# Scan decays from spread running sums, x convolved at its slab's end, B, C and z opened on high parts

## The chip, the cores and the metric

The kernel runs on one core of a Trainium2 chip. Its metric is the device time of one execution in microseconds (us). The time before is the median of three runs. Beside it stands one profiled execution, from which all rows below come.

## What is computed

One layer of a hybrid encoder for 256 tokens of width 2048. Its Mamba-2 (SSD) branch is what the change touches. Cut to that:

```python
xbc = silu(causal_depthwise_conv(xbc, conv_w, conv_b))      # x (4096), B (8 x 128), C (8 x 128)
dt = softplus(dt_raw + dt_bias); a = -exp(A_log)            # one decay rate for each of 64 heads
ad = dt * a; a_cs = cumsum(ad)                              # running sums of log decays
decay = exp(where(tril, a_cs[l] - a_cs[s], -inf))
y_diag = (C B^T * decay) @ (x * dt)
y = y_diag + y_off + x * D_skip                             # y_off: what comes from earlier chunks
yg = y * silu(z); yg = yg * rsqrt(mean(yg * yg) + EPS)      # mean over each of the 8 groups
y_ssd = (yg * norm_w) @ w_out
```

The kernel takes the 256 tokens as two blocks of 128 (b = 0, 1) and 64 heads as 8 groups of 8. For each group and block it needs the matrix of decays between each pair of tokens of a block for 8 heads, so 2 x 8 matrices of 128 x 128.

## The kernel before, in words

The kernel is one program with a queue written by hand for each engine. TensorE is `pe`, ScalarE is `act`, VectorE is `dve`, GpSimd is `pool`, and `sp_` only issues loads. Semaphores join them. The stages are setup, low, att, mla, ssd, g0, so, mix, h2, wq and all. The scan (ssd) lies between about 477 and 1026 us of the span.

**Units of weights.** All large products go by units of 1 MB of weights. SP loads a unit into one of four `raw` buffers (L582) when the low part of the unit four earlier has been made. ScalarE copies it, rounded, to `whi` (`hi`, L1154), of which there are two: it waits for TensorE to be done with the unit two earlier. VectorE makes the rest, `wlo` = raw - whi (`lo`, L1609). TensorE takes three products of a unit: activations high and low with `whi`, then activations high with `wlo`. In `channel_unit` these are L730, L731 and L736, in `token_unit` L705, L706 and L711. A unit whose `early` is set, or whose first input block k0 is over 0, starts its first two products when the high part is there, and waits for the low part only ahead of the third. Other units wait for the low part at the start.

**A group of the scan** is ten units (u to u+9): four of x (u to u+3), one of B (u+4), one of C (u+5), four of z (u+6 to u+9). TensorE's order in `ssd_pair` (L932) is this. Four x units; after the first of them the column sum of a modulation slab (L801), after the third `turn_y`, the transposes of the group before (L995), and the products of log decays k = 0, 1 (L943); after the fourth those of k = 2, 3. Then B, C and the first z unit, the transposes of x (L970), the second z unit, the three products of B and C (L977), the last two z units, and the 16 products of the decays with x and one more (L986, L988), which raise `y_done`.

**The decays before.** Four pieces k of 4 heads for one block each. GpSimd writes `rad` (L2350), upper triangle times log decay; TensorE multiplies by the strictly lower triangle into a bank of PSUM (L943); ScalarE takes the exponential into `mt` (L1367); VectorE multiplies by C B^T (L1968).

**VectorE's order in a group** (`ssd_pair`, L1919): quarter 0 of the modulation slab (`ada2`, L1656 and L1658: two loads of two row blocks each, four operations), `lo(u+4)`, quarter 1 of the slab, `lo(u+5)`, the four convolutions of x (L1936, L1943), `lo(u+6)`, the convolution of B, `lo(u+7)`, that of C, `lo(u+8)`, `lo(u+9)`, C B^T out of PSUM and the four products with decays, quarter 2, `lo(u+10)`, quarter 3, `lo(u+11)`; then, once `y_done` is raised, the sum of y (L1978 to L1984), `lo(u+12)`, the product with silu(z) (L1988), `lo(u+13)`, a row of the slab (L1780), and the norm (L1626, L1993), which raises `ytok_ready` for `turn_y`. `lo(u+12)` and `lo(u+13)` belong to the third and fourth x unit of the next group. They need `hi` of the same unit, so they follow the end of the first and second x unit on TensorE.

**GpSimd's order in a group** (L2338 on): `ada2` quarter 0, `rad` for k = 0, 1, `ada2` quarter 1, `rad` for k = 2, 3, quarter 2, then x times dt (L2359), times the decay to the end (L2362), times D_skip (L2365), then quarter 3. `ada2` (L2322) issues the two loads of a quarter. In the scan there are two buffers for them, so each load waits until VectorE is done with the load two earlier: the loads of quarter 1 wait for VectorE's work on quarter 0.

**ScalarE's order in a group** (L1359): `hi(u+4)`, the stores of the y turned by TensorE (`store_y`, L1354), two exponentials, the bias row of the slab, `hi(u+5)`, two exponentials, `hi(u+6)`, silu of x (L1385), `hi(u+7)`, silu of B and C, `hi(u+8)`, x by token, `hi(u+9)` and so on to `hi(u+13)`, then squares and root for the norm.

Ahead of the scan, in mla, TensorE makes two running sums (L917, L918), and ScalarE takes their exponentials (L1339, L1340).

## Time and profile before

| | before |
|---|---|
| median of three runs | 2717.84 us (2716.92 to 2720.22) |
| time of the profiled execution | 2719.44 us |
| its span | 2717.5 us |
| TensorE busy in the span | 2375.8 us, 87% |
| VectorE busy | 2045.8 us, 75% |
| ScalarE busy | 1022.8 us, 38% |
| GpSimd busy | 880.2 us, 32% |
| DMA, mean | 301 GB/s |

The span is what the profile shows from its first to its last instruction; the time of the execution lies 1.9 us above it. The timeline gives each instruction with start and length; matmuls overlap in it, so that the step from one start to the next is what one costs (0.12 us for a product of 256 columns), and its length is not. A busy share near 100% on one engine in a stretch does not say that it sets the pace: which wait ends last does.

### The profile page before, as it was taken

The numbers are of one execution on the slowest core, as the hardware profiler recorded it, in microseconds if no ns is written. First come the engines' busy times: TensorE is split into PE (matmuls) and PEld (weight loads), VectorE is DVE, ScalarE is ACT, GpSimd is POOL, SyncE is SP. The second block draws the span as 40 slices with busy tenths as digits, with TensorE's granted clock in tenths as the row PEclk, the third lists the DMA queues.
The fourth block names the chain that finished last, engine by engine and source line by source line (L and its number), as shares of the span: only waits on it lengthen the run. The fifth ranks groups of instructions, "written<-read, shape, count | busy, mean of one in ns | idle before, by whom it ended". The sixth has DMA issues, their size and how long they took to land.

```text
span 2717.5 us, 37673 instructions
## 1 busy us (share of the span) xinstructions
PE 2375.8 (87%) x14404; PEld 1979.5 (73%) x14404; DVE 2045.8 (75%) x2501; ACT 1022.8 (38%) x1449; POOL 880.2 (32%) x745
## 2 busy tenths in 40 slices
PE   4799999999999999999969967666667699999994
PEld 3689999888888889999859866666567664444441
DVE  6876789788888885444576899999999786665577
ACT  4255443344444444433343323227677750000000
POOL 0000011222222220000001466656666554444354
PEclk9799999999999999999989988888777799999998
DMA  9766679566666665555646899999999779999997
GB/s 398 303 222 227 217 250 337 206 216 213 214 215 217 217 217 172 186 186 185 255 180 242 346 420 419 419 415 391 401 412 398 328 274 413 413 413 414 414 412 259
DMA packets 143724, 817.89 MB, mean 301 GB/s; under 512 B 16552, under 2 KB 19232, under 8 KB 69328
## 3 DMA queue, kind: packets, MB, share of 16 engines
q0 software_dynamic: 93200, 477.21, 44.8%
q1 hardware_dynamic: 48480, 335.95, 33.5%
q10 hardware_dynamic: 1888, 2.59, 0.3%
q8 instruction: 106, 1.74, 0.3%
q14 instruction: 50, 0.41, 0.0%
HBM read 811.46 MB, written 4.23 MB: 300 GB/s over the span
## 4 chain that ended last, share of the span: by engine, by line
PE 66%; DVE 23%; DMA 4%; ACT 3%; issue 3%; ACTq 0%; POOL 0%; DVEq 0%; POOLq 0%
PE aux L1135 15%; DVE rrow L2139 11%; PE ps L730 10%; PE ps L731 9%; PE ps L736 9%; PE ps L705 4%; PE ps L706 4%; PE ps L711 4%; DVE rrow_first L2139 2%; DMA ada_in<-in_p_ada 1%; PE aux L986 1%; DMA rrow<-in_peer_u,acc 1%; DMA vden<-in_p_vd 1%; PE aux L943 1%; PE aux L1099 1%
## 5 line engine op out<-in xcount | busy, mean ns | idle before, releaser
L1609 DVE TENSOR_TENSOR wlo<-raw,whi 128x2048 fp32r<-128x2048 f32 x216 | 496.5, 2299 | 313.7 <-ACT whi L1154 307.6
L1154 ACT ACTIVATE whi<-raw 128x2048 fp32r<-128x2048 f32 x216 | 412.5, 1911 | 705.6 <-PE ps L736 517.4
L2229 DVE SCALAR_TENSOR_TENSOR ps<-vrow,acc,ps 128x1024 f32<-128x1024 f32 x235 | 302.6, 1288 | 175.8 <-DMA vrow<-in_p_vg,acc 159.1
L2408 POOL DMA_INDIRECT rrow<-in_peer_u,acc x218 | 351.2, 1611 | 210.2 <-DVE dots L2139 111.3
L730 PE MATMUL ps<-h_hi,whi 128*128 128x256 f32 x1552 | 389.3, 291 | 1.8 <-DVE h_lo L2070 1.3
L2139 DVE CUSTOM_DVE_ANT_0 rrow<-rrow,h 128x2048 f32<-128x2048 f32 x170 | 379.8, 2288 | 13.0 <-DMA rrow<-in_peer_u,acc 12.6
L731 PE MATMUL ps<-h_lo,whi 128*128 128x256 f32 x1552 | 376.9, 283 | 0.0
L2408 POOL DMA_INDIRECT vrow<-in_p_vg,acc x256 | 250.7, 979 | 255.1 <-DVE ps L2229 180.0
L730 PEld LDWEIGHTS ps<-h_hi,whi 128*128 128x128 f32 x1552 | 297.9, 192 | 17.2 <-issue 14.2
L731 PEld LDWEIGHTS ps<-h_lo,whi 128*128 128x128 f32 x1552 | 298.1, 192 | 5.7 <-issue 5.7
L2322 POOL DMA_DIRECT2D ada_in<-in_p_ada x128 | 69.4, 542 | 671.8 <-DVEq L1774 537.6
L1077 PE MATMUL aux<-hT,rT 128*128 128x128 f32 x1792 | 232.3, 292 | 47.3 <-ACT rT L1503 47.3
L1077 PEld LDWEIGHTS aux<-hT,rT 128*128 128x128 f32 x1792 | 225.6, 208 | 55.7 <-issue 42.0
L1135 PE MATMUL aux<-vden,wt 128*128 128x512 f32 x512 | 241.7, 595 | 0.0
L1658 DVE SCALAR_TENSOR_TENSOR acc<-ada_in,csil,acc 128x512 f32<-128x512 f32 x240 | 185.4, 773 | 39.8 <-DMA ada_in<-in_p_ada 28.1
L736 PE MATMUL ps<-h_hi,wlo 128*128 128x256 f32 x1552 | 202.1, 283 | 0.0
L736 PEld LDWEIGHTS ps<-h_hi,wlo 128*128 128x128 f32 x1552 | 193.3, 192 | 0.0
L1169 ACT ACTIVATE st<-st,con 128x2 f32<-128x2 f32 (+1 forms) x18 | 5.2, 294 | 499.2 <-DVE st L1636 498.9
L1135 PEld LDWEIGHTS aux<-vden,wt 128*128 128x128 f32 x512 | 97.9, 191 | 123.4 <-issue 123.4
L1503 ACT ACTIVATE rT<-ps 128x1024 f32<-128x1024 f32 x112 | 111.2, 1021 | 180.6 <-PE ps L1067 180.4
L1067 PE MATMUL ps<-con,rrow 128*128 128x128 f32 x768 | 136.4, 353 | 44.9 <-DMA rrow<-in_peer_u,acc 43.9
L1099 PE MATMUL aux<-oh 128*128 128x128 f32 x512 | 86.9, 331 | 94.1 <-ACT oh L1549 90.3
(358 smaller groups left out, 4349.5 us busy)
## 6 DMA issues: line engine op xcount, KB each, us to landing
raw<-in_p_in SPq DMA_DIRECT2D x104, 1024.0 KB, 4.9
ada_in<-in_p_ada POOLq DMA_DIRECT2D x128, 512.0 KB, 5.2
vden<-in_p_vd SPq DMA_DIRECT2D x64, 1024.0 KB, 8.0
ada_in<-in_p_ada SPq DMA_DIRECT2D x32, 1024.0 KB, 9.7
raw<-in_p_so SPq DMA_DIRECT2D x32, 1024.0 KB, 4.8
raw<-in_p_mo SPq DMA_DIRECT2D x16, 1024.0 KB, 7.3
raw<-in_p_bc SPq DMA_DIRECT2D x16, 1024.0 KB, 6.6
raw<-in_p_mix SPq DMA_DIRECT2D x16, 1024.0 KB, 4.9
```

The lines of the kernel that those rows point to most:

```text
L730: mm(o, wh, x_hi[:, k, :], start=(k == 0 and first), stop=False, skip_group_check=True)
L731: mm(o, wh, x_lo[:, k, :], start=False, stop=False, skip_group_check=True)
L736: last = mm(o, lo[:, kc, c:c + width], x_hi[:, k, :], start=False, stop=(k == klast), skip_group_check=True)
L1067: last = nc.tensor.transpose(ps[:, half, t // 4, (t % 4) * P:(t % 4) * P + P], row_tile(r)[:, c:c + P], ident)
L1077: last = mm(aux[:, 3, j * P:j * P + P], rT[:, kc, :], hT[b][:, kc, :], start=(kc == 0), stop=(kc == DC - 1), skip_group_check=True)
L1135: last = mm(aux[:, 2 * b + n, :], wt_column(b, 2 * u + q), vden[:, u % 4, q, n * W:n * W + W], start=(u == 0 and q == 0), stop=(u == NVU - ...
L1154: F(whi[:, n % 2, :, 0:cols_], raw[:, n % 4, :, 0:cols_], ACT.Copy).then_inc(hi_ready, 1)
L1609: V.tensor_tensor(wlo[:, n % 2, :, 0:cols_], raw[:, n % 4, :, 0:cols_], whi[:, n % 2, :, 0:cols_].bitcast(F32), ALU.subtract).then_inc(lo_ ...
L1658: last = V.scalar_tensor_tensor(acc_, tile[:, kc, :], csil[:, k:k + 1], acc_, ALU.mult, ALU.add)
L2139: last = V.tensor_tensor_reduce(row, row, h2[:, group // PEER_HEADS, :], 1.0, 0.0, ALU.mult, ALU.add, dots[:, group % 2, e:e + 1])
L2229: last = V.scalar_tensor_tensor(o, row, w, o, ALU.mult, ALU.add)
L2408: return G.indirect_dma_start(out=dst, out_offset=None, in_=table, in_offset=bass.IndirectOffsetOnAxis(ap=eid_all[:, r:r + 1], axis=0))
```

## The change

The decays. In mla TensorE makes the running sums of log decays for both blocks in two layouts, by token (kept over `adt`, now also called `cum`) and by head (`cumT`, 64 x 256). ScalarE writes `cumT` to DRAM (`cum_rows`) with 8 DMAs. In each group GpSimd issues one transfer that spreads the group's row of 2048 values over all 128 partitions straight into `mt`, once the group before has raised `y_done`; then it subtracts the sum by token and takes the minimum with 0, piece by piece, and ScalarE takes the exponential in place. `rad`, its products on TensorE and the semaphore `diff_done` go. What lies below the diagonal is no longer zero in `mt`; it is multiplied by the masked C B^T.

The order. On VectorE the convolutions of x stand ahead of `lo(u+5)`, those of B ahead of `lo(u+6)`, those of C ahead of `lo(u+7)`. B, C and the first z unit are `early`; ahead of the z unit TensorE waits for the convolutions of x. `turn_y` comes after the fourth x unit. ScalarE does `store_y` and all four exponentials after `hi(u+5)`. GpSimd's loop over i is unrolled.

```diff
--- before.py
+++ after.py
@@ -162,6 +162,7 @@
         dskip = sm("dskip", [P, HEADS])
         dtv = sm("dtv", [P, BLK, HEADS])
         adt = sm("adt", [P, BLK, HEADS])
+        cum = adt
         toend = sm("toend", [P, HEADS])
         fromst = sm("fromst", [P, HEADS])
         cos2 = sm("cos2", [P, BLK, ROPE])
@@ -253,7 +254,7 @@
         xend = at("xend", 172 * KB, [P, W])
         zs = at("zs", 174 * KB, [P, BLK, W])
         yg = at("yg", 178 * KB, [P, BLK, W])
-        rad = at("rad", 182 * KB, [P, 2, 4, P])
+        cumT = at("cumT", 150 * KB, [HEADS, SEQ])
         mt = at("mt", 186 * KB, [P, BLK, HG, P])
         cbm = at("cbm", 194 * KB, [P, 3, P])
         yjunk = at("yjunk", 196 * KB, [P, W])
@@ -468,10 +469,11 @@
         xt_ready = sem("xt_ready")
         xdt_ready = sem("xdt_ready")
         xskip_ready = sem("xskip_ready")
-        rad_ready = sem("rad_ready")
+        diff_ready = sem("diff_ready")
+        cum_stored, cum_before = c_in, 16
         cb_done = sem("cb_done")
         cb_read = sem("cb_read")
-        diff_done = sem("diff_done")
+        decay_in = sem("decay_in")
         decay_exp = sem("decay_exp")
         mt_ready = sem("mt_ready")
         y_done = sem("y_done")
@@ -550,6 +552,7 @@
 
         ada_rows = nc.dram_tensor("ada_rows", (1, ADA_ALL * W), F32, kind="Internal").ap()
         x1_kept = nc.dram_tensor("x1_kept", (SEQ, D), F32, kind="Internal").ap()
+        cum_rows = nc.dram_tensor("cum_rows", (GROUPS, BLK * HG * P), F32, kind="Internal").ap()
 
         order = ["setup", "low", "att", "mla", "ssd", "g0", "so", "mix", "h2", "wq", "all"]
         upto = order.index(stop)
@@ -743,7 +746,6 @@
 
 
             pe.sem_inc(pe_used, 2)
-            pe.sem_inc(diff_done, 2)
             pe.sem_inc(acc_summed, 2)
 
 
@@ -915,7 +917,10 @@
                 pe.wait_ge(adt_ready, 1)
                 pe.wait_ge(o_read, 4)
                 mm(aux[:, 2, 0:HEADS], strict, adt[:, 0, :], start=True, stop=True)
-                mm(aux[:, 2, HEADS:2 * HEADS], upper, adt[:, 1, :], start=True, stop=True).then_inc(cum_ready, 1)
+                for b in range(BLK):
+                    mm(aux[:, 2, (b + 1) * HEADS:(b + 2) * HEADS], upper, adt[:, b, :], start=True, stop=True)
+                    last = mm(aux[0:HEADS, 3, b * P:b * P + P], adt[:, b, :], upper, start=True, stop=True)
+                last.then_inc(cum_ready, 1)
                 pe.wait_ge(row_ready, ADA_MLA + 1)
                 for s in range(4):
                     for q in range(4):
@@ -934,33 +939,20 @@
                         u, bx, bb = 10 * g, 1 - g, g
                         grp = i * 2 + g
 
-                        def log_decays(ks):
-
-                            for k in ks:
-                                pe.wait_ge(rad_ready, grp * 4 + (k + 1))
-                                if k >= 2:
-                                    pe.wait_ge(decay_exp, grp * 4 + (k - 1))
-                                mm(aux[:, 3 - k % 2, :], strict, rad[:, k % 2, :, :].rearrange("p h l -> p (h l)"),
-                                   start=True, stop=True).then_inc(diff_done, 1)
-
                         for q in range(4):
                             channel_unit(U_SSD, u + q, i, N_SSD, h_hi, h_lo, 4 * q, DC - 1, slab_tiles(bx))
                             if q == 0 and grp:
 
                                 sum_slab(aux[:, 2, :], 1 - g, grp - 1 + ADA_SSD)
-                            if q == 2:
-
-                                pe.wait_ge(row_ready, grp + (ADA_SSD + 1))
-                                if not (first and g == 0):
-                                    turn_y(grp)
-                                log_decays((0, 1))
-                            if q == 3:
-                                log_decays((2, 3))
+                        if grp:
+                            turn_y(grp)
+                            pe.wait_ge(z_silu, grp)
                         for k in range(2):
                             channel_unit(U_SSD, u + 4 + k, i, N_SSD, h_hi, h_lo, 0, DC - 1,
-                                         [(ps[:, bb, k, 0:SEQ], 0, True)], kcs=DC)
+                                         [(ps[:, bb, k, 0:SEQ], 0, True)], kcs=DC, early=True)
                         zout = [ps[:, bx, b, :] for b in range(BLK)]
-                        token_unit(U_SSD, u + 6, i, N_SSD, h_hi, h_lo, 0, DC - 1, zout)
+                        pe.wait_ge(conv_done, grp * 6 + 4)
+                        token_unit(U_SSD, u + 6, i, N_SSD, h_hi, h_lo, 0, DC - 1, zout, early=True)
 
                         pe.wait_ge(silu_done, grp * 5 + 4)
                         if not (first and g == 0):
@@ -972,7 +964,7 @@
                         token_unit(U_SSD, u + 7, i, N_SSD, h_hi, h_lo, 4, DC - 1, zout)
 
                         pe.wait_ge(silu_done, grp * 5 + 5)
-                        pe.wait_ge(decay_exp, grp * 4 + 4)
+                        pe.wait_ge(row_ready, grp + (ADA_SSD + 1))
                         for k, (s, l) in enumerate(((0, 0), (1, 1), (0, 1))):
                             last = mm(aux[:, 2, k * P:k * P + P], bcT[:, 0, s * P:s * P + P],
                                       bcT[:, 1, l * P:l * P + P], start=True, stop=True)
@@ -1337,7 +1329,14 @@
                     F(oT_hi[:, 4 * q:4 * q + 4, :], oT[:, 4 * q:4 * q + 4, :], ACT.Copy).then_inc(o_hi_ready, 1)
                 act.wait_ge(cum_ready, 1)
                 F(toend[:, :], aux[:, 2, 0:HEADS], ACT.Exp)
-                F(fromst[:, :], aux[:, 2, HEADS:2 * HEADS], ACT.Exp).then_inc(decay_ready, 1)
+                F(fromst[:, :], aux[:, 2, 2 * HEADS:3 * HEADS], ACT.Exp)
+                F(cum[:, :, :].rearrange("p b h -> p (b h)"), aux[:, 2, HEADS:3 * HEADS], ACT.Copy)
+                F(cumT[:, :], aux[0:HEADS, 3, 0:SEQ], ACT.Copy).then_inc(decay_ready, 1)
+                act.wait_ge(decay_ready, 1)
+                for g in range(GROUPS):
+                    nc.scalar.dma_start(cum_rows[g:g + 1, :].rearrange("a (b j l) -> (a j) b l", b=BLK, j=HG),
+                                        cumT[g * HG:(g + 1) * HG, :].rearrange("j (b l) -> j b l", b=BLK))\
+                        .then_inc(cum_stored, 16)
                 for s in range(4):
                     for q in range(4):
                         hi(U_MLA, 4 * s + q + 2, 0, 0)
@@ -1363,9 +1362,9 @@
 
                         def decays(ks):
                             for k in ks:
-                                act.wait_ge(diff_done, grp * 4 + (k + 3))
-                                F(mt[:, k // 2, 4 * (k % 2):4 * (k % 2) + 4, :].rearrange("p h l -> p (h l)"),
-                                  aux[:, 3 - k % 2, :], ACT.Exp).then_inc(decay_exp, 1)
+                                act.wait_ge(diff_ready, grp * 4 + (k + 1))
+                                m = mt[:, k // 2, 4 * (k % 2):4 * (k % 2) + 4, :]
+                                F(m, m, ACT.Exp).then_inc(decay_exp, 1)
 
                         for k in (2, 3, 4):
 
@@ -1373,12 +1372,11 @@
                                 hi(U_SSD, u + k, i, N_SSD)
                             if k == 3 and not (first and g == 0):
                                 ada2_store(grp + ADA_SSD - 1)
+                        ada2_bias(grp + ADA_SSD)
+                        hi(U_SSD, u + 5, i, N_SSD)
                         if not (first and g == 0):
                             store_y(grp, grp * 4 - 4)
-                        decays((0, 1))
-                        ada2_bias(grp + ADA_SSD)
-                        hi(U_SSD, u + 5, i, N_SSD)
-                        decays((2, 3))
+                        decays((0, 1, 2, 3))
                         hi(U_SSD, u + 6, i, N_SSD)
                         for t in range(4):
                             act.wait_ge(conv_done, grp * 6 + (t + 1))
@@ -1927,7 +1925,6 @@
                         ada2(slab, 0, True, g)
                         lo(U_SSD, u + 4, i, N_SSD)
                         ada2(slab, 1, True, g)
-                        lo(U_SSD, u + 5, i, N_SSD)
 
                         def conv(tiles):
 
@@ -1948,12 +1945,13 @@
                         slab_done(U_SSD, u + 3, i, N_SSD)
                         conv([(xc[:, t, :], ps[:, 1 - g, t // 2, (t % 2) * SEQ:(t % 2) * SEQ + SEQ],
                                i * 8 + (4 * g + t)) for t in range(4)])
-                        lo(U_SSD, u + 6, i, N_SSD)
+                        lo(U_SSD, u + 5, i, N_SSD)
                         slab_done(U_SSD, u + 4, i, N_SSD)
                         conv([(bcT[:, 0, :], ps[:, g, 0, 0:SEQ], i * 2 + (32 + g))])
-                        lo(U_SSD, u + 7, i, N_SSD)
+                        lo(U_SSD, u + 6, i, N_SSD)
                         slab_done(U_SSD, u + 5, i, N_SSD)
                         conv([(bcT[:, 1, :], ps[:, g, 1, 0:SEQ], i * 2 + (40 + g))])
+                        lo(U_SSD, u + 7, i, N_SSD)
                         lo(U_SSD, u + 8, i, N_SSD)
                         lo(U_SSD, u + 9, i, N_SSD)
 
@@ -2333,23 +2331,29 @@
 
                 pool.wait_ge(ada2_used, 4 + 8 * ADA_SSD)
                 pool.wait_ge(decay_ready, 1)
+                pool.wait_ge(cum_stored, cum_before + 16 * GROUPS)
                 pool.wait_ge(params_in, 16 * 17)
 
                 pool.wait_ge(pe_used, U_SSD + 2)
-                with pool.Fori(0, 4) as i:
-                    S.enter(i, 4)
+                for i in range(4):
                     for g in range(2):
                         grp = i * 2 + g
+                        if grp:
+                            pool.wait_ge(y_done, grp)
+                        G.dma_start(mt[:, :, :, :].rearrange("p b h l -> p (b h l)"),
+                                    cum_rows[ds(grp, 1), :].broadcast_to([P, BLK * HG * P])).then_inc(decay_in, 16)
                         ada2(grp + ADA_SSD, 0, True)
                         hd = i * 2 * HG + g * HG
+                        pool.wait_ge(decay_in, grp * 16 + 16)
 
                         for k in range(4):
                             if k == 2:
                                 ada2(grp + ADA_SSD, 1, True)
-                            pool.wait_ge(diff_done, grp * 4 + (k + 1))
-                            G.tensor_tensor(rad[:, k % 2, :, :], upper.unsqueeze(1).broadcast_to([P, 4, P]),
-                                            adt[:, k // 2, ds(hd + 4 * (k % 2), 4)].unsqueeze(2).broadcast_to([P, 4, P]),
-                                            ALU.mult).then_inc(rad_ready, 1)
+                            m = mt[:, k // 2, 4 * (k % 2):4 * (k % 2) + 4, :]
+                            S.link(G.tensor_tensor(
+                                m, m, cum[:, k // 2, ds(hd + 4 * (k % 2), 4)].unsqueeze(2).broadcast_to([P, 4, P]),
+                                ALU.subtract))
+                            G.tensor_scalar(m, m, 0.0, None, ALU.min).then_inc(diff_ready, 1)
                         ada2(grp + ADA_SSD, 2, True)
 
                         pool.wait_ge(xt_ready, grp + 1)
@@ -2367,7 +2371,6 @@
                             if b:
                                 last.then_inc(xskip_ready, 1)
                         ada2(grp + ADA_SSD, 3, True)
-                S.leave(4)
             if on("mix"):
 
                 pool.wait_ge(pe_used, U_SO + 2)
```

## Rows read from the trace of the kernel before

**Rows 1.** The page: busy time by engine, the chain that ended last.

```profile
PE 2375.8 (87%) x14404; PEld 1979.5 (73%) x14404; DVE 2045.8 (75%) x2501; ACT 1022.8 (38%) x1449; POOL 880.2 (32%) x745
...
PE 66%; DVE 23%; DMA 4%; ACT 3%; issue 3%; ACTq 0%; POOL 0%; DVEq 0%; POOLq 0%
```

**Rows 2.** Windows, two groups of the scan: window, length, busy us by engine.

```profile
820.09:888.68 68.59, 68.03 (x453) 60.59 (x452) 55.25 (x66) 31.87 (x33) 19.74 (x17) 1.00 0.65 215
888.68:957.59 68.91, 68.25 (x452) 60.60 (x452) 56.12 (x66) 31.86 (x33) 18.27 (x17) 1.00 0.63 215
```

**Rows 3.** The chain of waits in this group: start, us, what.

```profile
911.07 5.68 DMA ada_in<-in_p_ada
...
918.46 2.29 DVE wlo L1609
920.75 1.81 DVE xc L1936 x4
922.57 4.67 DVE xc L1943 x12
927.24 2.21 DVE wlo L1609
```

**Rows 4.** Timeline of TensorE in this group: start, length, instruction, idle before.

```profile
907.64 1.06 PE L995 MATMUL aux<-con,yg 128*128 128x128 f32 x8 [0.56 <-DVE yg L1993]
908.54 1.88 PE L943 MATMUL aux<-rad,con 128*128 128x512 f32 x4
...
916.01 1.88 PE L943 MATMUL aux<-rad,con 128*128 128x512 f32 x4
...
921.56 2.08 PE L736 MATMUL ps<-h_hi,wlo 128*128 128x256 f32 x16
...
927.32 2.08 PE L736 MATMUL ps<-h_hi,wlo 128*128 128x256 f32 x16
929.49 0.50 PE L705 MATMUL ps<-whi,h_hi 128*128 128x512 f32 x1
...
935.08 1.03 PE L970 MATMUL aux<-con,xc 128*128 128x128 f32 x8
```

**Rows 5.** Timeline of VectorE in this group.

```profile
903.30 2.29 DVE L1609 TENSOR_TENSOR wlo<-raw,whi 128x2048 fp32r<-128x2048 f32 x1 [1.54 <-ACT whi L1154]
...
910.50 2.29 DVE L1609 TENSOR_TENSOR wlo<-raw,whi 128x2048 fp32r<-128x2048 f32 x1
913.48 2.21 DVE L1658 SCALAR_TENSOR_TENSOR acc<-ada_in,csil,acc 128x512 f32<-128x512 f32 x2 [0.68 <-DMA ada_in<-in_p_ada]
916.77 1.54 DVE L1658 SCALAR_TENSOR_TENSOR acc<-ada_in,csil,acc 128x512 f32<-128x512 f32 x2 [1.08 <-DMA ada_in<-in_p_ada]
```

**Rows 6.** Timeline of GpSimd in this group: pieces of rad, loads of quarter 1.

```profile
895.09 2.05 POOL L2350 TENSOR_TENSOR rad<-con,adt 128x512 f32<-128x512 f32 x2
909.41 0.60 POOL L2322 DMA_DIRECT2D ada_in<-in_p_ada  x1 [12.27 <-DVEq L1774]
911.07 0.53 POOL L2322 DMA_DIRECT2D ada_in<-in_p_ada  x1 [1.06 <-DVEq L1774]
911.62 3.52 POOL L2350 TENSOR_TENSOR rad<-con,adt 128x512 f32<-128x512 f32 x2
```

**Rows 7.** A GpSimd operation on 2048 columns; landing of a spread row.

```profile
1369.22 5.51 POOL L2395 TENSOR_SCALAR adabc<-adabc 128x2048 f32<-128x2048 f32 x1 [17.94 <-DMA adabc<-ada_rows]
...
DMA to landing us min/median/max: 4.9/13.9/18.4
```

**Rows 8.** Windows around a pause of TensorE; PEclk is third from the end.

```profile
474.20:476.00 1.80, 0.00 (x0) 0.00 (x0) 1.52 (x3) 1.72 (x1) 0.00 (x0) 1.00 0.71 269
476.00:480.00 4.00, 3.95 (x14) 2.45 (x15) 3.78 (x4) 0.19 (x1) 2.94 (x4) 0.57 0.71 256
480.00:484.00 4.00, 4.00 (x36) 4.00 (x35) 0.30 (x1) 0.00 (x0) 0.42 (x1) 1.00 0.96 360
```

**Rows 9.** Timeline of ScalarE at the start of mla.

```profile
384.49 1.92 ACT L1154 ACTIVATE whi<-raw 128x2048 fp32r<-128x2048 f32 x1 [4.45 <-PE ps L736]
```

## The prediction

> **What bounds the kernel now.** I read the page first, then windows cut at the ends of the groups of the scan, then the chain of waits inside one group, then each engine's timeline there. The page shows TensorE busy for 87% of the span and on 66% of the chain that ended last [rows 1]. That is an average over many stages, and the change touches the scan alone, so the windows count more. A group takes 68.6 or 68.9 us, TensorE is busy for 68.0 to 68.3 of it, VectorE for 55 to 56 [rows 2]. So TensorE looks like the whole bound, and every product taken from it looks like a gain. The chain of the group that begins at 888.68 says something else. Its middle doesn't run over TensorE. It goes over a load of the modulation slab that took 5.68 us, VectorE's work on it, `lo(u+5)`, the convolutions of x and `lo(u+6)`, and only then into TensorE's first z unit [rows 3]. TensorE ends the C unit at 929.24, and `lo(u+6)` ends at 929.45. The two engines arrive together; the kernel is balanced at that place.
>
> What ties VectorE there? The load of quarter 1 can be issued only when VectorE has used quarter 0: at 909.41 and 911.07 [rows 6]. VectorE comes to quarter 0 only after `lo(u+13)`, which began at 903.30 after 1.54 us of waiting for the high part [rows 5], and that high part waits for TensorE to end the second x unit of this very group. So there is a loop: second x unit, `hi`, `lo(u+13)`, norm, quarter 0, load, quarter 1 (ends at 916.77 + 1.54 = 918.31 [rows 5]), `lo` and convolutions, TensorE again. Nothing in the change shortens it ahead of 918.31.
>
> **The change part by part.**
>
> *Products removed.* A channel unit costs TensorE 927.32 - 921.56 = 5.76 us, of which the 16 low products take 1.92 and the high parts 3.84 [rows 4]. The B unit's high parts therefore began at 921.56 - 3.84 = 917.72, so the two products of log decays at 916.01 cost 1.71 us. A group has two such pairs: 3.4 us, 27 us over the eight groups. With `turn_y` a unit later its wait of 0.56 us [rows 4] goes as well. Without any other wait the slab of x ends at 916.01 - 1.71 - 0.56 - 1.06 = 912.7, `turn_y` at 913.7, the B unit at 919.5, and the C unit's high parts at 923.3.
>
> *Convolutions ahead of `lo(u+5)`.* VectorE is free at 918.31, 5.6 us after the slab's end. The convolutions took 927.24 - 920.75 = 6.49 us and a low part 2.21 [rows 3]. New: convolutions from 918.4 to 924.9, `lo(u+5)` to 927.1. TensorE is due to use it at 923.3, so it stands still for **3.8 us**. Then the low products end the C unit at 929.0, and the z unit follows at once, because it is open on its high part. Before it began at 929.49 [rows 4]. The 3.4 us freed, and the 0.56, shrink to 0.5 us at this point; in the other groups, which are 0.3 us shorter, it is a little less. I take 0.4 a group, **-3 us** over eight.
>
> *The clock after the pause.* Before 476.0 TensorE had stood still for 1.8 us. In the four us after it the granted clock was 0.57 on average and 1.00 on both sides: part of it at 1.2 GHz instead of 2.4 [rows 8]. That lost (1 - 0.57) x 4 = 1.7 us. The new pause is twice as long and falls in every group. Bounds: nothing, if the chip stays at 2.4 GHz; 2.4 us, if the low products and some 3 us of the z unit all run at half. I take 1.7, the row's own value, in each of eight groups: **+14 us**. The Trainium skill, page "TensorE: Matmul & The Clock Gate", section "HAM oscillation — how this bites in real kernels", describes a loop that pauses in each turn and so starts each turn at the low clock; it speaks against this change, and the trace agrees for the one pause that it has here.
>
> *GpSimd's share.* Before, two pieces of `rad` cost 2.05 us undisturbed [rows 6], 1.03 each. Now each piece is a subtraction like it, and a minimum: a one-input operation took 5.51 us for 2048 columns [rows 7], 1.38 for 512. Four pieces rise from 4.1 to 9.6 us. Pieces 2 and 3 follow the loads of quarter 1, beside VectorE's work on that quarter. There the two engines hinder each other: two pieces took 3.52 us instead of 2.05 [rows 6], and VectorE's first pair 2.21 instead of the 1.54 of the second [rows 5]. VectorE's `lo(u+4)` ends at 912.7. After it GpSimd has 4.8 us to do and VectorE 3.1. If they take turns throughout, quarter 1 ends near 920.6 instead of 918.31: 2.3 us more. If the minimums fit into VectorE's 1.08 us of waiting for the load [rows 5] and around it, nothing. I take the middle, 1.1 us, **+9 us** for eight groups. The Trainium skill, page "SBUF — State Buffer", section "SBUF: two separate sides", has VectorE with two inputs from SBUF and GpSimd exclude each other for a whole instruction; by that the 2.3 would hold in each group and the sum would be 10 us higher.
>
> *The spread transfer.* `y_done` rises at 888.7. A like transfer landed in 4.9 us at best and 13.9 in the median of three, behind other large ones [rows 7]. Taking 6, pieces 0 and 1 run from about 895 to 900 or 902, among VectorE's sum of y, where it had slack of 1.54 us before `lo(u+13)` [rows 5]. The loads of quarter 1 are due on the same queue at 909.4 [rows 6], so 7 us of cover remain. The loads of quarter 0 are behind it on that queue, and are used at 907.4 only. The extra MB per group goes into DMA engines that are busy for 0.63 to 0.65 of the time [rows 2]. Cost nothing; without the cover, see the rival.
>
> *ScalarE.* The exponentials now wait for piece 3, at about 920, and `hi(u+6)` stands behind them: done by 924, and TensorE wants it at 929. Squares, silu and SP's loads of `raw` follow the same low parts as before, and move with them. In mla ScalarE gets two copies and eight issues. At GpSimd's 0.53 us an issue [rows 6] that is 4.2 us, and under 1 us for the copies, against 4.45 us of waiting [rows 9]; even 0.7 us late, that high part is wanted 3.8 us after it is ready. The few small products for the sums fall into TensorE's wait for `oT_lo` there. Cost nothing.
>
> *Sum.* Per group -0.4 + 1.7 + 1.1 = 2.4 us, times eight: +19. The profiled span is 2717.5 and its execution 2719.44; both stand within 0.1% of the median 2717.84, to which I add: **2737 us**. With the terms at their ends (clock 1.5 and lock 0; clock 2.4 and lock 2.3) this case spans 2726 to 2752.
>
> **The rivals.**
>
> *The freed time comes through (not slower).* The place is the start of the convolutions of x. If quarter 1 were done by 916.5, `lo(u+5)` would be there by 923.3 + 1.9 and the pause too short to matter; if by 914.6, there is no pause. Then TensorE alone paces a group: 68.8 - 3.4 - 0.6 = 64.8, in eight groups 32 us: 2686. It decides at 1.8 us off the loop before 918.31. For it: TensorE's busy share. Against it: the load's issue hangs on quarter 0, and that on TensorE. Chance 0.15.
>
> *The pause costs no clock.* Then -0.4 plus 0 to 1.1 a group, 2714 to 2724. For it: only one pause of this length stands in my rows. Against it: it cost 1.7. Chance 0.2.
>
> *The spread lands late.* If it takes 18 us, the largest landing [rows 7], pieces 0 and 1 end near 912, and the first load of quarter 1 goes out 3 us late: another 24 us, 2761. It decides from about 15 us. Against it: nothing large stands ahead of it on its queue. Chance 0.07.
>
> *It doesn't do what it says.* "As its slab ends" is not what the rows give: the convolutions begin 5.7 us after that. This is part of the forecast, whose chance is 0.58.
>
> **How the numbers follow.** A measurement of this kernel tells about 0.2% (5.4 us) from no change. Faster: the first rival, and a third of the second, 0.22. Same: most of the rest of the second and the lowest edge of the forecast, 0.11. Slower: 0.67. The range runs from 2708 to 2765: it holds the forecast, the second rival and half of the third, and leaves the first out.
>
> **What would show it.** In the trace after: a pause of TensorE of 3.8 to 5 us inside the C unit, ahead of its low products, released by `lo(u+5)`; granted clock below 1.00 just after it; the convolutions still starting after the last operation on quarter 1, not at the slab's end; the work on quarter 1 longer than 2.21 + 1.54 us; groups of 70 to 72 us. I am wrong if groups are under 67 us, if the C unit has no pause, or if quarter 1 is done well ahead of the C unit's high parts.

## The result, and the profile after

The changed kernel takes 2735.8 us (median of four runs, 2731.91 to 2736.64), against 2717.66 for the kernel before. The ratio is 1.0063, with a 95% interval of 1.0052 to 1.0075: slower by 18 us, and clear of noise. The profiled execution took 2731.91 us, the fastest of the four, and its span is 2729.9 us. So the trace shows 12.4 of the 18 us.

The page of the changed kernel: busy time by engine, and the chain that ended last.

```profile
PE 2361.6 (87%) x14346; PEld 1977.7 (72%) x14346; DVE 2052.1 (75%) x2501; ACT 1026.4 (38%) x1451; POOL 931.7 (34%) x785
...
PE 60%; DVE 27%; DMA 5%; issue 4%; ACT 3%; POOL 1%; ACTq 0%; DVEq 0%; POOLq 0%
```

Beside [rows 1] TensorE is busy for 14 us less, GpSimd for 51 us more, and the span has grown. On the chain TensorE's share fell from 66% to 60%, VectorE's rose from 23% to 27% and that of transfers from 4% to 5%. Windows cut at the ends of three groups of the scan say more (window, length, busy us by engine, then granted clock, DMA share, GB/s):

```profile
617.38:685.56 68.18, 64.66 (x445) 59.07 (x444) 56.06 (x65) 32.32 (x33) 26.73 (x22) 1.00 0.66 233
827.53:899.24 71.71, 67.21 (x445) 61.35 (x444) 56.07 (x65) 32.20 (x33) 23.62 (x22) 0.95 0.63 221
899.24:968.72 69.48, 66.14 (x445) 60.56 (x444) 55.95 (x65) 32.21 (x33) 25.83 (x22) 0.98 0.64 228
```

TensorE's work in the first of these groups fell to 64.7 us, from 68.0 to 68.3 [rows 2], but the groups take 68.2, 71.7 and 69.5 us. There are two kinds of loss in them. The first is idle time: TensorE stands still once for 3.3 to 4.5 us in each of the eight groups. The second is in the clock column: 1.00 in one group only, 0.93 to 0.98 in the seven others (0.95 and 0.98 in the two shown). The 0.93 is the first group's, which holds a stretch of low clock at its start too, as that of the kernel before does (0.98). Where it is below 1.00 TensorE's busy time is larger as well, for the same products. The last `y_done` of the scan rises at 1039.59, before at 1026.19: 13.4 us later. The rest of the kernel is 1.0 us shorter.

The chain of waits in the group that begins at 899.24 (start, us, what):

```profile
921.28 4.73 DMA ada_in<-in_p_ada
...
928.38 1.90 DVE xc L1933 x4
930.28 4.67 DVE xc L1940 x12
934.96 2.21 DVE wlo L1607
...
937.21 3.67 PE ps L739 x16
```

It still begins with a load of quarter 1, issued at the same place in the group. The convolutions of x start at 928.38, 29.1 us into the group. The slab of x had ended at 923.24, as TensorE's timeline of the same group shows (start, length, instruction, idle before):

```profile
923.24 1.03 PE L987 MATMUL aux<-con,yg 128*128 128x128 f32 x8
...
927.95 2.08 PE L739 MATMUL ps<-h_hi,wlo 128*128 128x256 f32 x16
...
937.21 3.67 PE L739 MATMUL ps<-h_hi,wlo 128*128 128x256 f32 x16 [3.34 <-DVE wlo L1607]
...
946.16 1.04 PE L962 MATMUL aux<-con,xc 128*128 128x128 f32 x8
```

This is [rows 4] after the change. The products of log decays are gone and `turn_y` (L987) doesn't wait. The C unit's high parts end at 933.87, and then TensorE stands still for 3.34 us, released by `wlo`. The 16 low products that cost 1.92 us before now take 3.7. VectorE's and GpSimd's timelines there:

```profile
913.87 2.29 DVE L1607 TENSOR_TENSOR wlo<-raw,whi 128x2048 fp32r<-128x2048 f32 x1 [2.63 <-ACT whi L1146]
...
923.55 2.27 DVE L1656 SCALAR_TENSOR_TENSOR acc<-ada_in,csil,acc 128x512 f32<-128x512 f32 x2 [0.20 <-DMA ada_in<-in_p_ada]
926.03 2.20 DVE L1656 SCALAR_TENSOR_TENSOR acc<-ada_in,csil,acc 128x512 f32<-128x512 f32 x2 [0.21 <-DMA ada_in<-in_p_ada]
```

```profile
899.54 0.53 POOL L2343 DMA_DIRECT2D mt<-cum_rows  x1 [4.28 <-PE aux L980]
...
906.51 1.04 POOL L2353 TENSOR_TENSOR mt<-mt,adt 128x512 f32<-128x512 f32 x1 [4.63 <-DMA mt<-cum_rows]
...
919.59 0.62 POOL L2320 DMA_DIRECT2D ada_in<-in_p_ada  x1 [5.86 <-DVEq L1772]
921.28 0.53 POOL L2320 DMA_DIRECT2D ada_in<-in_p_ada  x1 [1.07 <-DVEq L1772]
921.83 2.43 POOL L2353 TENSOR_TENSOR mt<-mt,adt 128x512 f32<-128x512 f32 x1
924.35 1.80 POOL L2356 TENSOR_SCALAR mt<-mt 128x512 f32<-128x512 f32 x1
926.14 1.55 POOL L2353 TENSOR_TENSOR mt<-mt,adt 128x512 f32<-128x512 f32 x1
927.77 1.81 POOL L2356 TENSOR_SCALAR mt<-mt 128x512 f32<-128x512 f32 x1
```

VectorE waited 0.20 and 0.21 us for the loads, where it waited 0.68 and 1.08 before [rows 5], and both its pairs are stretched from 1.54 to 2.2 us or more, where before only the first was. GpSimd's pieces 2 and 3 (the last four rows) take 7.6 us for work of 5.0 undisturbed: 1.03 for a subtraction and 1.49 for a minimum, their shortest rows. The spread landed 7.0 us after its issue, and GpSimd then waited 5.86 us for VectorE: it had slack.

### The profile page after: what moved, and what is told of

Read it like the earlier page. It is cut to its first block, busy times and chain, and to the rows that moved or that the text cites. A ratio compares the mean times of both kernels' runs of the same rounds, so it can differ in the third digit from the quotient of the medians.

```text
span 2729.9 us, 37280 instructions
## 1 busy us (share of the span) xinstructions
PE 2361.6 (87%) x14346; PEld 1977.7 (72%) x14346; DVE 2052.1 (75%) x2501; ACT 1026.4 (38%) x1451; POOL 931.7 (34%) x785
## 4 chain that ended last, share of the span: by engine, by line
PE 60%; DVE 27%; DMA 5%; issue 4%; ACT 3%; POOL 1%; ACTq 0%; DVEq 0%; POOLq 0%
PE aux L1127 15%; DVE rrow L2137 11%; PE ps L739 9%; PE ps L733 8%; PE ps L734 8%; PE ps L708 4%; PE ps L709 4%; PE ps L714 4%; DMA ada_in<-in_p_ada 2%; DVE rrow_first L2137 2%; DVE acc L1656 1%; DVE xc L1940 1%; DVE wlo L1607 1%; PE aux L978 1%; DMA rrow<-in_peer_u,acc 1%
## 5 line engine op out<-in xcount | busy, mean ns | idle before, releaser
L1607 DVE TENSOR_TENSOR wlo<-raw,whi 128x2048 fp32r<-128x2048 f32 x216 | 504.7, 2337 | 330.2 <-ACT whi L1146 324.7
L733 PE MATMUL ps<-h_hi,whi 128*128 128x256 f32 x1552 | 383.4, 287 | 2.9 <-DVE h_lo L2068 1.3
L739 PE MATMUL ps<-h_hi,wlo 128*128 128x256 f32 x1552 | 213.8, 293 | 30.5 <-DVE wlo L1607 30.5
L739 PEld LDWEIGHTS ps<-h_hi,wlo 128*128 128x128 f32 x1552 | 203.5, 202 | 32.1 <-DVE wlo L1607 32.1
```

The lines of the kernel that those rows point to most:

```text
L733: mm(o, wh, x_hi[:, k, :], start=(k == 0 and first), stop=False, skip_group_check=True)
L739: last = mm(o, lo[:, kc, c:c + width], x_hi[:, k, :], start=False, stop=(k == klast), skip_group_check=True)
L1607: V.tensor_tensor(wlo[:, n % 2, :, 0:cols_], raw[:, n % 4, :, 0:cols_], whi[:, n % 2, :, 0:cols_].bitcast(F32), ALU.subtract).then_inc(lo_ ...
```

## The experiments

Two explanations stood against each other. *The loop*: the low part of the C unit can't come before VectorE is through with quarter 1, which hangs on TensorE's second x unit; time taken from TensorE ahead of it turns into a pause, and the pause costs clock. *The rivals*: the new order is what spoils it; GpSimd and VectorE hinder each other; the transfers cost time. Every kernel was timed beside the kernel before on the same chip; that one took 2718.6 us beside the decays alone, the order alone, the filled pause and quarter 1 late, 2720.9 beside the half filled pause, and 2719.5 beside the other four. A ratio is to the kernel before. Each trace shows one execution, and in it the scan begins up to 9 us earlier or later than in others, so that groups of the scan are compared by their own lengths.

**Decays alone.** The new decays with the orders of before on TensorE, VectorE and ScalarE (against the changed kernel, cut):

```diff
-                        if grp:
-                            turn_y(grp)
-                            pe.wait_ge(z_silu, grp)
...
-                        token_unit(U_SSD, u + 6, i, N_SSD, h_hi, h_lo, 0, DC - 1, zout, early=True)
+                        token_unit(U_SSD, u + 6, i, N_SSD, h_hi, h_lo, 0, DC - 1, zout)
...
                         ada2(slab, 1, True, g)
+                        lo(U_SSD, u + 5, i, N_SSD)
```

> The new decays with the order of before. Theory (the loop through quarter 1 of the slab, then the clock): the low part of the first z unit still ends where it did, 41 us into a group, so TensorE has 3.4 us less to do and stands still ahead of that unit instead, long enough to lose 1.7 to 2.5 us of clock. Groups of 70 to 71.5 us, 2731 to 2740 us in all. Rival (the freed products are a gain, and the new order spoils it): groups of 65 us, 2690 us.

Measured 2730.3 us, ratio 1.005 (1.0033 to 1.0067). Two of its groups:

```profile
751.87:820.27 68.40, 65.14 (x445) 59.15 (x444) 57.35 (x66) 32.19 (x33) 28.42 (x22) 1.00 0.65 231
820.27:891.29 71.02, 66.72 (x445) 60.27 (x444) 55.57 (x65) 32.31 (x33) 23.60 (x22) 0.98 0.62 223
```

And its waits (who waited for whom, us in total, times, longest):

```profile
PE ps L708 <- DVE wlo L1606: 21.4, 8, 2.7
```

TensorE has 65.1 us to do, and the groups take 68.4. It stands still for 2.7 us ahead of each first z unit (L708). Three groups lost clock behind it: the first (granted clock 0.72 from 516 to 522 us, 1.00 in the six us before) and two that took 71.0 and 70.4 us. The other five took 68.4 to 68.8. The total lies 0.7 us under the range I gave, and five of seven groups under theirs of 70 to 71.5: the pause was there, but 2.7 us cost clock less often than I had said. How often it did in the other executions is not known: the traced one took 2724.4 us and is the fastest of four, 6 us under the median. The rival's 2690 is out. The products removed brought nothing.

**Order alone.** The decays of before with the new orders (against the kernel before, cut):

```diff
+                        if grp:
+                            turn_y(grp)
+                            pe.wait_ge(z_silu, grp)
...
+                        token_unit(U_SSD, u + 6, i, N_SSD, h_hi, h_lo, 0, DC - 1, zout, early=True)
...
-                        lo(U_SSD, u + 5, i, N_SSD)
```

> The new order with the decays of before. Theory: TensorE keeps its 3.4 us of products, so it reaches the low products of the C unit about when their low part is ready; a pause under 1 us, clock at 1.00, groups 0.3 to 0.5 us shorter than before: 2713 to 2717 us. Rival (the order is what costs): a pause of several us all the same, 2728 to 2738 us.

Measured 2712.2 us, ratio 0.9978 (0.9968 to 0.9987), 0.8 us under my range. Two groups:

```profile
822.70:890.61 67.91, 67.91 (x453) 60.42 (x452) 55.29 (x65) 32.05 (x33) 17.24 (x17) 1.00 0.63 219
890.61:958.66 68.05, 68.05 (x452) 60.52 (x452) 55.75 (x65) 32.05 (x33) 15.76 (x17) 1.00 0.61 216
```

TensorE is busy for the whole of each group. The same convolutions ahead of the same `lo(u+5)` leave no pause where TensorE still has its log decays to do. So the order is no loss by itself; it gains 6 us. The groups after the first take 67.8 to 68.1 us, on average 0.85 less than before, where I had expected 0.3 to 0.5; 0.56 of it is the wait ahead of `turn_y`. The traced execution was the slowest of ten (2718.7 us). Its last `y_done` rises at 1026.50, as late as before: its scan began some 7 us later, behind stages that the edit doesn't touch, with a granted clock of 0.85 between 100 and 200 us of the span instead of 0.89.

**Filled pause.** The changed kernel, with products put into the pause whose result nobody reads:

```diff
+                for f in range(filler):
+                    mm(aux[:, 3, 0:SEQ], hi[:, f % kcs, 0:width], x_hi[:, f % DC, :], start=True, stop=True,
+                       skip_group_check=True)
                 wait_unit(base, j, i, per)
```

> The changed kernel with 30 more products of 256 columns, whose results nobody reads, inside the C unit between its high and its low products: 3.6 us of work in a pause of 3.3 to 4.5. Theory: what was lost was clock. The granted clock stays at 1.00, the low part comes no later, and each group loses its 2.1 us of slow products: groups of 68.3 to 68.8 us, 2714 to 2721 us. Rival (the time is VectorE's and GpSimd's, the clock is a by-product): 2735 us as with the change, or a little more.

Measured 2716.7 us, ratio 1.0000 (0.9991 to 1.0010). Two groups:

```profile
815.78:884.96 69.18, 68.29 (x475) 62.69 (x474) 56.14 (x65) 32.21 (x33) 23.60 (x22) 1.00 0.64 228
884.96:952.96 68.00, 68.00 (x474) 62.61 (x474) 55.33 (x65) 32.22 (x33) 25.74 (x22) 1.00 0.65 233
```

The clock is at 1.00 in all eight groups, though every one of them has 3.6 us more work than the changed kernel's. Nineteen us are gone with work added, and nothing taken away. So the whole loss against the kernel before was clock. What the pause itself keeps back is another sum, and quarter 1 late shows it.

**Half filled**, with 14 products instead of 30:

```diff
-                                         filler=30 * k)
+                                         filler=14 * k)
```

> As the filled pause, but with 14 products instead of 30: 1.7 us of work, so 1.6 to 2.8 us of pause stay in each group. Theory (what costs is the clock, and how much hangs on how long TensorE stands still): such pauses cost it in a few groups, as pauses of 2.7 us did with the decays alone (two groups of eight), not in nearly all as pauses of 3.3 to 4.7 us do: 2716 to 2725 us, between filled (2716.7) and unfilled (2735.8). Rival (any pause of over a microsecond costs the same): 2731 to 2736 us.

Measured 2722.1 us, ratio 1.0009 (0.9997 to 1.0021). Its waits:

```profile
PE ps L742 <- DVE wlo L1611: 19.5, 8, 3.7
```

Pauses of 1.7 to 2.6 us and one of 3.7 were left. Behind the three longest (3.7, 2.6 and 2.4) the clock fell. The 2.6 was in the first group; the groups of the other two took 71.6 and 70.3 us, and the five others 68.0 to 68.7, behind pauses of 1.7 to 2.3. The expectation counts two groups of eight for the decays alone; it was three. Longer pauses cost clock more often, but a length alone doesn't decide: 2.7 us cost it in three cases of eight.

**Quarter 1 late.** The changed kernel, with VectorE's quarter 1 moved:

```diff
                         lo(U_SSD, u + 4, i, N_SSD)
-                        ada2(slab, 1, True, g)
...
                         lo(U_SSD, u + 7, i, N_SSD)
+                        ada2(slab, 1, True, g)
                         lo(U_SSD, u + 8, i, N_SSD)
```

> The changed kernel with VectorE's quarter 1 of the slab moved from ahead of the convolutions of x to behind the low part of the second z unit. Theory: the convolutions begin at the slab's end, 24 us into a group, the low part of the C unit is there in time, TensorE never stops and alone sets the pace: groups of 64.5 to 65.5 us, 2683 to 2693 us. Rival (GpSimd and VectorE hindering each other, or the larger transfers, make the time): the pieces 2 and 3 still run beside VectorE's low parts, groups of 68 us or more, 2715 us or more.

Measured 2689.4 us, ratio 0.9890 (0.9873 to 0.9906). Two groups:

```profile
801.37:865.78 64.41, 64.41 (x445) 59.02 (x444) 54.67 (x65) 31.98 (x33) 25.58 (x22) 1.00 0.70 246
865.78:930.19 64.41, 64.41 (x445) 59.02 (x444) 54.67 (x65) 31.97 (x33) 27.90 (x22) 1.00 0.68 245
```

Every group after the first takes 64.4 us, which is TensorE's work. In the first group shown the slab of x ends 24.0 us into the group, and the convolutions begin at 24.2. This is the gain that the change could have had: 46 us below the changed kernel, 29 below the kernel before. Whether it needs the new order is open: no run has the new decays, the orders of before and a late quarter 1.

**Quarter 1 late in the kernel before.** The same move with the old decays and order, behind the convolution of C:

```diff
-                        ada2(slab, 1, True, g)
                         lo(U_SSD, u + 5, i, N_SSD)
...
                         conv([(bcT[:, 1, :], ps[:, g, 1, 0:SEQ], i * 2 + (40 + g))])
+                        ada2(slab, 1, True, g)
```

> The kernel before, with its own decays and order, but quarter 1 behind the convolution of C. Theory: before, TensorE and VectorE arrived together, so the loop through quarter 1 held back no more than 0.3 us a group; the wait of 0.56 us ahead of turn_y stays. Groups of 68.2 to 68.6 us, 2713 to 2718 us. Rival (moving quarter 1 is a gain by itself, whatever else is done): as much as it brought to the changed kernel, 2672 us.

Measured 2715.9 us, ratio 0.9989 (0.9979 to 0.9998); groups of 68.6 us, with the wait of 0.56 us ahead of `turn_y` still in them. The move is worth 3 us there and 46 in the changed kernel. Neither it nor the removed products gain much alone: the two bounds lay 0.3 us apart in the groups of 68.9 us.

**Pieces early.** The changed kernel with GpSimd's four pieces ahead of the loads of quarter 1, to take the hindrance away from VectorE's quarter 1:

```diff
-                            if k == 2:
-                                ada2(grp + ADA_SSD, 1, True)
...
+                        ada2(grp + ADA_SSD, 1, True)
                         ada2(grp + ADA_SSD, 2, True)
```

> The changed kernel with all four pieces of GpSimd ahead of the two loads of quarter 1, so that none of them runs beside VectorE's work on that quarter. Theory: it spares VectorE 0.66 us on the second pair of operations of quarter 1 and perhaps some of its 0.2 us of waiting turns into more; the loads still come after quarter 0, so the pause stays at 2.7 us or more and most groups still lose clock: 2722 to 2733 us. Rival (hindrance between the two engines makes the loss): quarter 1 comes 2 us earlier, 2717 us or less.

Measured 2744.8 us, ratio 1.0097 (1.0081 to 1.0114). Both theories missed. GpSimd in the group that begins at 835.83:

```profile
842.45 1.03 POOL L2351 TENSOR_TENSOR mt<-mt,adt 128x512 f32<-128x512 f32 x1 [3.64 <-DMA mt<-cum_rows]
...
855.42 1.54 POOL L2354 TENSOR_SCALAR mt<-mt 128x512 f32<-128x512 f32 x1
857.51 0.63 POOL L2320 DMA_DIRECT2D ada_in<-in_p_ada  x1 [0.55 <-DVEq L1772]
860.73 0.54 POOL L2320 DMA_DIRECT2D ada_in<-in_p_ada  x1 [2.60 <-issue]
```

and VectorE:

```profile
853.63 1.99 DVE L1991 TENSOR_SCALAR yg<-yg,st 128x512 f32<-128x512 f32 x2
...
865.53 1.54 DVE L1656 SCALAR_TENSOR_TENSOR acc<-ada_in,csil,acc 128x512 f32<-128x512 f32 x2 [2.35 <-DMA ada_in<-in_p_ada]
867.22 1.90 DVE L1933 TENSOR_SCALAR xc<-ps,cols 128x256 f32<-128x256 f32 x4 [0.15 <-DVE acc L1656]
```

The four pieces took from 842.45 to 856.96, 14.5 us for some 10 of undisturbed work, beside VectorE's low parts and product with silu(z). VectorE's norm (L1991) took 1.99 us beside them instead of 1.01. In this group the first load of quarter 1 went out 21.7 us into the group. In the six others after the first both went out together at 22.9 to 23.2, where the changed kernel issues the first at 20.4 to 20.6, and the second 1.7 us behind it in six of seven. The convolutions began at 30.7 to 32.1 us into the group instead of 29.1 to 30.3, and the pauses grew to 4.9 to 6.3 us in these seven groups. So the hindrance has a price after all: it has it where GpSimd's work stands ahead of the loads, in the loop.

**Both moves.** Quarter 1 late and the pieces early, the two diffs above together:

> Quarter 1 behind the low part of the second z unit, and all four pieces ahead of its loads. Theory: TensorE alone paces the groups already with the first of the two, at 64.4 us, so the second brings nothing: 2686 to 2692 us, the same as with the first alone (2689.4). Rival (GpSimd's pieces still cost something): 2 us or more below that.

Measured 2693.1 us, ratio 0.9906 (0.9889 to 0.9922), an interval that overlaps that of quarter 1 late. Not lower, and six groups of 65.0 to 65.3 us instead of 64.4, with pauses of 0.3 to 0.6 us. From the issue of the first spread to the last `y_done` this trace has 518.4 us, quarter 1 late 514.3. I had expected no difference; in these traces the early pieces cost a little even with the loop open.

**The spread twice.** With quarter 1 late, GpSimd waits for the spread and then issues it once more:

```diff
+                        pool.wait_ge(decay_in, grp * 32 + 16)
+                        G.dma_start(mt[:, :, :, :].rearrange("p b h l -> p (b h l)"),
+                                    cum_rows[ds(grp, 1), :].broadcast_to([P, BLK * HG * P])).then_inc(decay_in, 16)
...
-                        pool.wait_ge(decay_in, grp * 16 + 16)
+                        pool.wait_ge(decay_in, grp * 32 + 32)
```

> Quarter 1 late as before in this study, and the transfer that spreads the running sums done twice in each group, one after the other. Theory: the transfer is hidden; the pieces of GpSimd come some 5 to 7 us later, which delays the loads of quarter 1, and these now have slack: 2686 to 2693 us, no change against 2689.4. Rival (the spread transfers cost time in the DMA queues or by their latency): 5 us a group or 0.5 us a group of contention, 2693 to 2730 us.

Measured 2692.2 us, ratio 0.9906 (0.9890 to 0.9923), against 0.9890 with one. The intervals overlap, and the median lies at the upper edge of my range; five of the seven groups after the first still take 64.4 or 64.5 us, one 64.9 and one 66.9. Another MB in each group, and a first piece 7 to 9 us later, cost 0 to 3 us in eight groups. A single transfer is lost in that, so I take it as hidden.

## Why the prediction was right, and which terms were off

*TensorE's due time and VectorE's.* The steps that fix the pause held closely. Forecast for the group was a pause of 3.8 us inside the C unit, released by `lo(u+5)`, or up to 5 with the hindrance; measured 3.34 in the group shown, 3.3 to 4.5 over all and 3.8 on average. That the 3.4 us freed would shrink to almost nothing is borne out as well: take the clock's loss, worked out below, from the groups after the first, and they are 0.3 us shorter than before on average. Filled, the kernel is level with the one before. The groups of 70 to 72 us that I forecast came in four of the seven; the other three took 68.2 to 69.5.

*The clock.* Direction and size held, and the filled pause shows the mechanism. On the chain TensorE needs 1.92 + 5.44 = 7.36 us at full clock from the start of the low products to that of the transposes of x. Two groups have these rows there, the one that begins at 617.38 and kept its clock, and the one that begins at 899.24:

```profile
655.53 2.17 PE ps L739 x16
...
663.17 0.87 PE aux L962 x8
...
937.21 3.67 PE ps L739 x16
...
946.33 0.87 PE aux L962 x8
```

The first took 7.64 us, so 0.28 is the start behind a pause and not the clock; the second 9.12. The eight groups took 17.0 us more than eight times 7.36. Less 0.28 each, 14.7 us is clock, 1.8 a group; I had 1.7 from [rows 8]. The windows behind the same two pauses show the clock (third from the end):

```profile
655.50:657.50 2.00, 1.97 (x16) 1.98 (x17) 1.89 (x5) 0.00 (x0) 0.00 (x0) 1.00 0.42 61
937.20:939.20 2.00, 1.99 (x9) 1.99 (x10) 1.89 (x5) 0.00 (x0) 0.00 (x0) 0.50 0.34 74
939.20:941.20 2.00, 2.00 (x12) 1.92 (x12) 2.00 (x1) 0.29 (x1) 0.00 (x0) 0.65 0.95 397
```

The pause in the first was 3.5 us, and the clock stayed. In seven groups of eight it fell, and those lost 1.3 to 2.6 us each; the two that lost least among them had pauses of 3.3 and 3.4. So the 1.7 was a good mean of a price that one row couldn't tell to vary. The Trainium skill, "TensorE: Matmul & The Clock Gate", section "HAM oscillation — how this bites in real kernels", has a loop start at the low clock after each turn's pause; the trace agrees in seven turns of eight.

*GpSimd beside VectorE.* This term was mis-sized: +1.1 us a group was forecast, and next to nothing was measured. Over the seven groups after the first, quarter 1 ended 29.0 to 30.2 us into a group, against 28.9 to 29.8 before, on average 0.1 later. The stretching came as said, 2.27 and 2.20 us in the group shown, but VectorE waited less for the loads. There the second load landed in 4.73 us instead of 5.68, and quarter 1 ended at 928.23, 29.0 us into the group, against 29.6 before. What made the load land sooner stays open. The Trainium skill, "SBUF — State Buffer", section "SBUF: two separate sides", has GpSimd and a VectorE operation with two inputs from SBUF shut each other out; the stretched rows agree, the 10 us more by that rule didn't come. Putting the pieces ahead of the loads instead was a loss, as the experiment showed.

*The sum.* 2737 forecast, 2735.8 measured. Of the 13.4 us that the scan grew, 14.7 are clock and -1.3 all the rest, where I had +14 and, with -3 and +9, +6. With the terms as the trace has them (the rest 7 us less, clock 1 us more) the sum is 2731, and the profiled execution took 2731.9. The median is 4 us higher. Only this execution has a trace; the clock's price, or the stages ahead of the scan, can make such a difference. So that the forecast came as near as 1 us to the median is in part luck.

*Costs set to nothing.* The spread transfer landed in 4.8 to 7.6 us and was hidden, as far as its doubling can show. GpSimd stood waiting for VectorE ahead of the loads, for 5.86 us in the group shown. Outside the scan the kernel is 1.0 us shorter, so the new work in mla cost nothing that the trace shows.

*The rivals.* "The freed time comes through" had the right condition, quarter 1 out of the way of the convolutions; with quarter 1 late it came to 2689 us, where I had worked out 2686. It needed another change than this one. "The pause costs no clock" held in one group of eight, and "The spread lands late" in none.

## What to carry to other kernels

When two engines arrive together at one place, work taken from one of them turns into a pause; before removing it, follow the other engine's chain back to where it starts, and look there for what can be moved out of it. Here one block of four operations, whose result nothing in the loop needed so early, stood in it: moving it is worth 3 us without the change and 46 with it. And a pause of TensorE of 3.3 to 4.5 us in every turn of the loop cost more than its length here, since the clock fell behind seven of eight: 30 products that nobody needed, put into each, made the kernel 19 us faster.

## What was not expected of the hardware

Pauses of the same length don't cost the same. Of eight pauses of 2.7 us (decays alone) three cost clock; of eight of 3.3 to 4.5 us seven did, and the one that didn't was of 3.5 us. GpSimd's minimum over 512 columns took 1.49 us undisturbed and up to 3.4 beside VectorE's work, more than the 1.38 worked out from a 2048-column row; four pieces of 10 us undisturbed took 14.5.

One load of a group can go out late for no reason that the trace shows. In the changed kernel it is the second load of quarter 1 in the group that begins at 827.53: it went out 3.2 us behind the first instead of 1.7, 2.6 of them put down to no engine, and this group has the longest pause, 4.5 us. The traces of the decays alone, the half filled pause and quarter 1 late have the same once, at 843.85, 844.08 and 824.95, and that of the pieces early at 860.73, in the group shown. With quarter 1 late GpSimd had done nothing for 5.7 us ahead of that pair of loads, so work in front of them isn't the condition. The pause of 3.7 us in the half filled kernel is behind such a load. The cause stays open.
